# Gathering Key pages during attention and moving modulation pieces in an eight-core decoder layer

## The edit

The Key page gather moves from after the prompt's scores to the time when the pool chunk has been used, into that chunk's slot (E1). Piece 7 is summed on VectorE in the value stage, and pieces 5 and 6 take their turn there earlier. Pieces 10 and 11 are summed on VectorE in the MLP. Pieces 8 and 9 stay products of TensorE and move to the first LayerNorm. The slots and the order of the loads change with it: the first conv chunk now goes to slot E0, which the value weights hold until the end of the value stage. The down projection's sums lie in three PSUM banks.

```diff
-CHUNKS = ([("ada", j) for j in range(6)] + [("ada", 6), ("wq", 0), ("cv", 0), ("cv", 1), ("pl", 0), ("cv", 2)]
+
+ADA_IN_MLP = {10: 4, 11: 8}
+CHUNKS = ([("ada", j) for j in range(8)] + [("wq", 0), ("cv", 0), ("cv", 1), ("pl", 0), ("cv", 2)]
           + [("g", j) for j in range(6)]
-          + [("br", 1), ("br", 2), ("ada", 7), ("br", 0), ("ada", 8), ("wo", 0), ("ada", 9), ("wo", 1), ("ada", 10), ("ada", 11), ("gu", 0)]
-          + [c for i in range(1, FFC) for c in (("gu", i), ("dn", i - 1))] + [("dn", FFC - 1)])
+          + [("br", 1), ("br", 2), ("br", 0), ("wo", 0), ("wo", 1), ("ada", 8), ("ada", 9), ("gu", 0)]
+          + [c for i in range(1, FFC) for c in [("gu", i), ("dn", i - 1)] + [("ada", j) for j, n in ADA_IN_MLP.items() if n == i - 1]]
+          + [("dn", FFC - 1)])
 CHUNK_AT = {c: n for n, c in enumerate(CHUNKS)}
...
 FIRST_LOADS = [(("ada", 0), E0), (("ada", 1), E1), (("ada", 2), E0), (("ada", 3), E1)]
-LATER_LOADS = [(("ada", 4), E1), (("ada", 5), W1), (("ada", 6), E1), (("wq", 0), W1), (("cv", 0), E1), (("cv", 1), E0), (("pl", 0), L0),
-               (("cv", 2), E1), (("g", 0), E0), (("g", 1), L0), (("g", 2), E1), (("g", 3), L1), (("g", 4), E0), (("g", 5), L0),
-               (("br", 1), E1), (("br", 2), L1), (("ada", 7), E0), (("br", 0), L0), (("ada", 8), L2), (("wo", 0), L3),
-               (("ada", 9), E1), (("wo", 1), L1), (("ada", 10), E0), (("ada", 11), L0), (("gu", 0), L2)]
-MLP_LOADS = [(c, (L3, E1, L1, E0, L0, L2)[n % 6]) for n, c in enumerate(CHUNKS[CHUNK_AT["gu", 0] + 1:])]
+LATER_LOADS = [(("ada", 4), E1), (("ada", 5), W1), (("ada", 6), E1), (("ada", 7), W1), (("wq", 0), E1), (("cv", 0), E0), (("cv", 1), L0),
+               (("pl", 0), E1), (("cv", 2), E0), (("g", 0), L0), (("g", 1), E0), (("g", 2), L1), (("g", 3), L2), (("g", 4), L0),
+               (("g", 5), E0), (("br", 1), L1), (("br", 2), L2), (("br", 0), E1), (("wo", 0), L0), (("wo", 1), E0),
+               (("ada", 8), L3), (("ada", 9), L1), (("gu", 0), L2)]
+MLP_LOADS = [(c, (E1, L0, E0, L1, L2)[n % 5]) for n, c in enumerate([c for c in CHUNKS[CHUNK_AT["gu", 0] + 1:] if c[0] != "ada"])]
+MLP_LOADS.insert(3, (("ada", 10), L3))
+MLP_LOADS.insert(MLP_LOADS.index((("gu", 7), E0)) + 1, (("ada", 11), L3))
 LOADS, SLOTS = zip(*FIRST_LOADS, *LATER_LOADS, *MLP_LOADS)
...
-ADA_SUMMED = (4, 5, 6)
+ADA_SUMMED = (4, 5, 6, 7, 10, 11)
 ADA_SUMS = {j: 2 * KD * (n + 1) for n, j in enumerate(ADA_SUMMED)}
...
 V_EV = [4 + 3 * n for n in range(KD + 1)]
-ADA_IN_V = {22: 4, 42: 5, 62: 6}
+ADA_IN_V = {22: 4, 39: 5, 55: 6}
 ADA_T_LAG = 3
-ADA_BANKS = [(3, 2) if j in (7, 8) else (6, 7) for j in range(NADA)]
+ADA_ROWS = [(6, 0)] * 10 + [(3, 0)] * 2
+ADA_TRS = [(7, 0)] * 10 + [(3, P)] * 2
 NS = 2 * DS + 32
...
         R = Region(r_k, 2 * KB16)
-        kpage, vpage = R("kpage", [P, NPG, HALF]), R("vpage", [P, NPG, HALF])
+        kpage = Region(r_e + WVSZ, KB16)("kpage", [P, NPG, HALF])
+        vpage = Region(r_k + KB16, KB16)("vpage", [P, NPG, HALF])
         sg = Region(r_w1, KB16)("sg", [P, 3 * KD, N])
...
                     sp.wait_ge(s["kb_done"], 1)
-                elif i == L0 and CHUNK_BEFORE[c] is None or c == ("cv", 1):
+                elif i == L0 and CHUNK_BEFORE[c] is None or c == ("cv", 0):
                     sp.wait_ge(s["v_done"], KD + 1)
-                elif i == L1 and CHUNK_BEFORE[c] is None:
+                elif i in (L1, L2) and CHUNK_BEFORE[c] is None:
                     sp.wait_ge(s["s_done"], H)
-                elif i in (L2, L3) and CHUNK_BEFORE[c] is None:
+                elif i == L3 and CHUNK_BEFORE[c] is None:
+                    sp.wait_ge(s["ov_done"], 1)
+                elif c == ("br", 0):
                     sp.wait_ge(s["ss_done"], 1)
-                    sp.wait_ge(s["ov_done"], 1)
                 sp.dma_start(chunk_view(c), a[c[0]][c[1]]).then_inc(slot_in[i], 16)
...
             pool.dma_start(out["u_own"], u[:, :, :]).then_inc(s["out_u"], 16)
+            pool.wait_ge(*used("pl", 0))
+            for g in range(NPG):
+                pool.indirect_dma_start(kpage[:, g, :], None, a["cache_k"],
+                                        bass.IndirectOffsetOnAxis(ap=offs[:, g:g + 1], axis=0)).then_inc(s["kpg_in"], 16)
             pool.wait_ge(s["pext_done"], 5)
...
             pool.wait_ge(slot_in[SLOT["g", 3]], 16 * SLOT_TURN["g", 3])
-            for g in range(NPG):
-                pool.indirect_dma_start(kpage[:, g, :], None, a["cache_k"],
-                                        bass.IndirectOffsetOnAxis(ap=offs[:, g:g + 1], axis=0)).then_inc(s["kpg_in"], 16)
-            pool.wait_ge(slot_in[SLOT["g", 5]], 16 * SLOT_TURN["g", 5])
             pool.indirect_dma_start(vpage[:, :, :].rearrange("p g n -> p (g n)"), None, a["cache_v"].rearrange("(r j) n -> r (j n)", j=NPG),
...
             pool.wait_ge(s["vec_in"], 16)
+            G.tensor_scalar(aln[:, :], vec[:, V_L1G:V_L1G + 2 * KD], ALPHA, None, ALU.mult).then_inc(s["ab_done"], 1)
             for i in range(KD // 2):
...
                 G.tensor_tensor(lnA[:, 2 * i:2 * i + 2, :], mod[:, j, 0:2, :], g1, ALU.mult).then_inc(s["ab_done"], 1)
-            G.tensor_scalar(aln[:, :], vec[:, V_L1G:V_L1G + 2 * KD], ALPHA, None, ALU.mult).then_inc(s["ab_done"], 1)
...
             A.activation(et[:, :, :], et[:, :, :], ACT.Ln, bias=1.0).then_inc(s["e_done"], 1)
+            modrow_copy(7)
             act.wait_ge(s["vnew_done"], 3)
...
                     A.activation(sq[:, 2 * i:2 * i + 2, :], r[:, 2 * i:2 * i + 2, :], ACT.Square).then_inc(s["sq_done"], 1)
+                if n == 0:
+                    modrow_copy(8)
                 act.wait_ge(s["var_done"], n + 1)
...
             norm(0)
-            modrow_copy(11)
+            modrow_copy(9)
             for i in range(FFC):
...
                 A.activation(sil[i % 2][:, :, :], pair(4 + 2 * (i % 2), N), ACT.Silu).then_inc(s["sil_done"], 1)
+                for j, n in ADA_IN_MLP.items():
+                    if n == i - 1:
+                        modrow_copy(j)
             norm(1)
...
-            def ada_sums(j):
+            def ada_sums(j, steps=range(2 * KD)):
...
                 dve.wait_ge(slot_in[SLOT["ada", j]], 16 * SLOT_TURN["ada", j])
-                if j == 6:
-                    dve.wait_ge(*used("ada", 4))
-                for i in range(2 * KD):
+                if j >= 6:
+                    dve.wait_ge(*used("ada", j - 2 if j < 10 else j - 4))
+                for i in steps:
                     k, c = i // 2, i % 2
...
             modulation(5)
+            ada_sums(7)
             modulation(6)
...
             V.tensor_tensor(zt[:, :, :], zt[:, :, :], et[:, :, :], ALU.subtract).then_inc(s["nl_done"], 1)
+            modulation(7)
             V.tensor_tensor(sel[:, :, :], ident[:, 0:H, None].to_broadcast([P, H, P]),
...
                 branch(n)
-                if n == 8:
-                    modulation(7)
-            modulation(8)
...
                 residual(k, pair(k // 2, N)[:, k % 2, :], G1, ax, "r_done")
-                if k == 5:
-                    modulation(9)
             dve.wait_ge(s["r_done"], 2 * KD)
             centre(0)
-            dve.wait_ge(s["ab_done"], KD // 2 + 1)
             divide(0)
+            modulation(8)
             for k in range(KD):
-                if k == 2:
-                    modulation(10)
+                if k == 4:
+                    modulation(9)
+                dve.wait_ge(s["ab_done"], max(3, k // 2 + 2))
                 if k % 2 and k + 1 < KD:
...
                 V.tensor_scalar(h2[:, k, OWN:N], r[:, k, OWN:N], lnA[:, k, 1:2], lnB[:, k, 1:2], ALU.mult, ALU.add).then_inc(s["h2_done"], 1)
-            modulation(11)
             for i in range(FFC):
...
                 V.tensor_tensor(ff[i % 2][:, :, :], pair(5 + 2 * (i % 2), N), sil[i % 2][:, :, :], ALU.mult).then_inc(s["ff_done"], 1)
+                for j, n in ADA_IN_MLP.items():
+                    if n in (i, i + 1):
+                        ada_sums(j, range(KD) if n == i + 1 else range(KD, 2 * KD))
+                    elif n == i - 1:
+                        modulation(j)
             dve.wait_ge(s["x1_done"], KD)
...
                     pe.wait_ge(s["vb_ev"], 2)
+                if j == 11:
+                    pe.wait_ge(s["mod_done"], 11)
+                b, at = ADA_ROWS[j]
                 w = taken(("ada", j))
...
                     for g in range(4):
-                        m = mm(ps[32 * g:32 * g + 2, 6, 0:P], rowsel[:, 1 - c:3 - c], x[:, g * P:(g + 1) * P], start=c == 0, stop=c == 1)
+                        m = mm(ps[32 * g:32 * g + 2, b, at:at + P], rowsel[:, 1 - c:3 - c], x[:, g * P:(g + 1) * P], start=c == 0, stop=c == 1)
                 m.then_inc(s["w_used"], 1)
...
             pe.wait_ge(s["own_mod"], 1)
-            gemm(("wq", 0), 4, own, (0, 1), "q_done", ([("v_ev", V_EV[KD - 2])], []))
+            gemm(("wq", 0), 4, own, (0, 1), "q_done", ([("v_ev", V_EV[KD - 2])], []),
```

(75 more changed lines are left out.)

## The program it belongs to

```python
mod = silu(c) @ ada_w + ada_b                 # 1024 -> 6*1024; six vectors
sh1, sc1, g1, sh2, sc2, g2 = split(mod, 6)
h = x * (1 + sc1) + sh1
z = h @ w_in                                  # q, k, v, forget, conv (3), pool, gates (3*1024)
att = forgetting_attention(q, [k_past, k], [v_past, v])   # the sample's past comes from paged caches
merged = (gate0 * (att @ w_br_attn) + gate1 * (conv_out @ w_br_conv)
          + gate2 * (pool_out @ w_br_pool))
x = LN1(alpha * x + g1 * (merged @ w_o))
h2 = x * (1 + sc2) + sh2
a, b = split(h2 @ w_gate_up, 2)               # FF = 2816
x = LN2(alpha * x + g2 * ((silu(a) * b) @ w_down))
```

## Where the time went without the edit

| | before |
|---|---|
| median time, us | 451.03 |
| time of the profiled execution, us | 452.79 |
| its span, slowest core, us | 451.0 |
| spans of the 8 cores, us | 440.0 to 451.0 |
| TensorE busy | 423.3 us, 94% |
| VectorE busy | 165.7 us, 37% |
| ScalarE busy | 90.8 us, 20% |
| GpSimd busy | 56.6 us, 13% |
| HBM over the span | 242 GB/s |

### Its profile

The page is one execution under the profiler, slowest core; times in us unless marked ns, Lnnn a source line. Parts: engine busy times, 40 slices in busy tenths (PEclk is TensorE's granted clock), DMA queues, the critical chain, the costliest instruction groups (busy, mean ns, idle before and its releaser), DMA issues.

```text
span 451.0 us, 8851 instructions; the slowest of 8 cores (440.0 to 451.0 us)
## 1 busy us (share of the span) xinstructions
PE 423.3 (94%) x3938; PEld 402.7 (89%) x3938; DVE 165.7 (37%) x334; ACT 90.8 (20%) x195; POOL 56.6 (13%) x86
## 2 busy tenths in 40 slices
PE   3879999999999999999959999999999999999993
PEld 2769999999999999789946999998999999999992
DVE  0328719999526565765001013323500000000025
ACT  1426625201134121321112120003000000000013
POOL 0002003042530016005210000100400000000000
PEclk9999999999999999999996999999999999999998
DMA  7999952533459789257998589999999998884001
GB/s 194 277 334 324 335 165 103 187 119 126 154 211 315 232 286 323 81 159 242 306 338 291 179 279 342 328 336 337 341 338 360 374 336 294 282 290 163 1 1 49
DMA packets 13910, 109.72 MB, mean 243 GB/s; under 512 B 3144, under 2 KB 3856, under 8 KB 7344
## 3 DMA queue, kind: packets, MB, share of 16 engines
q1 hardware_dynamic: 11088, 103.52, 68.2%
q0 software_dynamic: 976, 4.85, 3.4%
q10 hardware_dynamic: 1808, 0.78, 0.7%
HBM read 107.37 MB, written 1.75 MB: 242 GB/s over the span
## 4 chain that ended last, share of the span: by engine, by line
PE 85%; DMA 5%; DVE 4%; issue 3%; SPq 1%; ACT 1%; DVEq 0%; ACTq 0%
PE ps L1255 27%; PE ps L1453 16%; PE ps L1219 11%; PE ps L1465 9%; DMA hx<-in_x 5%; PE ps L1072 3%; PE ps L1131 2%; PE ps L1438 2%; PE ps L1133 2%; PE ps L1132 2%; PE ps L1110 1%; DVE negmax L895 1%; PE ps L1111 1%; PE ps L1419 1%; PE ps L1402 1%
## 5 line engine op out<-in xcount | busy, mean ns | idle before, releaser
L1255 PE MATMUL ps<-hown,slot 128*128 128x136 f32 (+2 forms) x704 | 86.1, 284 | 0.0
L1255 PEld LDWEIGHTS ps<-hown,slot 128*128 128x128 f32 x704 | 85.0, 192 | 0.3 <-issue 0.2
L1453 PE MATMUL ps<-h,slot 128*128 128x136 f32 x640 | 75.8, 279 | 0.0
L1453 PEld LDWEIGHTS ps<-h,slot 128*128 128x128 f32 x640 | 74.9, 190 | 0.0
L1027 DVE TENSOR_TENSOR ff<-ps,sil 128x272 f32<-128x272 f32 x11 | 4.9, 442 | 106.3 <-PE ps L1453 103.1
L1465 PE MATMUL ps<-ff,slot 128*128 128x136 f32 x352 | 42.6, 279 | 0.0
L1465 PEld LDWEIGHTS ps<-ff,slot 128*128 128x128 f32 x352 | 41.6, 190 | 0.0
L1072 PE MATMUL ps<-slot,ct 128*2 128x128 f32 x576 | 19.3, 284 | 7.6 <-DMA slot<-in_ada 7.6
L1219 PE MATMUL ps<-wvhi,hhi 128*128 128x260 f32 x128 | 26.3, 286 | 0.0
L682 ACT ACTIVATE sil<-ps 128x272 f32<-128x272 f32 x11 | 4.4, 397 | 107.6 <-PE ps L1453 100.3
L1219 PE MATMUL ps<-wvhi,hlo 128*128 128x260 f32 x128 | 25.4, 280 | 0.0
(11 more groups left out here) (251 smaller groups left out, 614.0 us busy)
## 6 DMA issues: line engine op xcount, KB each, us to landing
slot<-in_ada SPq DMA_DIRECT2D x11, 2048.0 KB, 18.8
slot<-in_gu SPq DMA_DIRECT2D x11, 2048.0 KB, 13.4
slot<-in_g SPq DMA_DIRECT2D x6, 2048.0 KB, 11.1
slot<-in_dn SPq DMA_DIRECT2D x11, 1024.0 KB, 11.2
slot<-in_cv SPq DMA_DIRECT2D x3, 2048.0 KB, 10.7
slot<-in_br SPq DMA_DIRECT2D x3, 2048.0 KB, 14.8
hx<-in_x SPq DMA_DIRECT2D x8, 516.0 KB, 23.5
slot<-in_wo SPq DMA_DIRECT2D x2, 2048.0 KB, 18.1
```

The costliest lines, as they stand in the source:

```text
L1255: m = mm(o, w[:, k, t * P:(t + 1) * P], x[:, k, :], start=k == 0, stop=k == depth - 1)
L1453: m = mm(ps[:, b, (t % 2) * N:(t % 2 + 1) * N], w[:, k, t * P:(t + 1) * P], h2[:, k, :], start=k == 0, stop=k == KD - 1)
```

## Expected

TensorE was taken to bound the kernel. From 443 us, the level of cores that don't wait: 443 - 4.9 + 0.8 + 0.5 + 1.5 = 441, put at 440.0 us for a possible profit from the emptier queue; range 435.5 to 446.0.

## Measured

New time over old: 1.0255, so slower.

The changed kernel takes 461.91 us (median of 4 runs, 461.14 to 471.28) where 451.03 had been measured; the ratio to the kernel before is 1.0255, with a 95% interval of 1.0205 to 1.0304. It is slower, where faster was forecast. A second comparison on another chip, with 10 runs of it, gave 460.2 against 454.02 us (19 runs): 1.0091 (1.0046 to 1.0135), which is slower too, but by less than 2%. The size of the loss differs, the sign doesn't. The ratios leave out slow executions, two of four before (478.67 and 479.55 us) and one of four after in the first comparison, one of 19 and four of ten in the second, where the medians without them are 453.9 and 458.5 us.

The account below looks back on a forecast made before the run.

Parts of the forecast that it names:

- the Key gather leaves a crowded stretch: At the sample attention on the slowest core: 4.95 us wait and about 4.7 us of lost clock speed go, 9.6 us.
- four modulation pieces leave TensorE's path: Pieces 7 to 10 and half of 11 cost 8.4 us on the path before, 3.5 us afterwards: 4.9 us less.
- the first conv chunk comes a little late: After the value stage: chunk wanted at 140.0 us, landing at 142.3 us; 1.5 us added to the sum.
- the sum's start: 443 us, from the level of cores passing the sample attention without waiting, put near 441 to 443 us.
- the sum's silence on the small transfers: Around the first scores: the sum had no term for the mask or small state transfers, only the conv chunk's 1.5 us.
- the gather can cost something beside the softmax: In the attention: the gather might open a 5 us wait with a clock fall, leaving 450 us; no separate chance given.
- The 0.8 us that the prediction gave back around the first LayerNorm: Around the first LayerNorm: 0.8 us lost because piece 10 had hidden part of the residual sums there.
- The short product for piece 5: Piece 5's rows come three steps earlier than VectorE's sums end: 0.5 us lost.
- The strongest way to the other side: Late conv chunk or gather beside the softmax opens a 5 us wait, clock falls on every core: 10 us back, 450 us.
- A chance of 0.04 for slower: Whole kernel: chances given were 0.66 for faster by over 2%, 0.30 for within 2%, 0.04 for slower.

## Afterwards

### Why the prediction was wrong

The prediction said 440.0 us, because the Key gather leaves a crowded stretch (9.6 us on the slowest core), four modulation pieces leave TensorE's path (4.9 us), and the first conv chunk comes a little late (1.5 us lost). The kernel took 461.9 us. **The main cause is the block mask.** It is a transfer of 32 KB (`blk`) that the first attention scores need. It came so late that TensorE stood 15.4 us on the slowest core. With the small state transfers ahead of it issued in the value stage, and nothing else altered, the changed kernel fell from 460.2 to 451.1 us on one chip (7.4 us instead of 9.1 if the changed kernel is taken at 458.5 us, the other median of the section on the result), and TensorE no longer waited at the first scores on any core. That is more than the whole loss against the kernel before, which took 454.0 us there. It is not all of the miss: 451.1 us still lies above the forecast's range, which ended at 446.0. What makes up the rest is in the points on the sum's start, the conv chunk and the gather, and in what follows them.

- *The step that failed is the sum's silence on the small transfers.* It had no term for the mask or for what stands ahead of it, and so took their cost as nothing. The prediction asked of each weight chunk whether it comes in time, and took the moved conv load as a matter of that chunk alone. It didn't ask what else flies beside it. With the conv chunk held back, the weights fill the DMA engines almost without a pause from 136 to 168 us. The sample's states, 34 KB in about a thousand pieces, then took 32.5 us in place of 13.6, and the mask behind them in their queue 29.8 us. With the states out of its way the mask passed in 4.5 to 7.4 us beside the same weights. In the kernel before VectorE already stood 2.4 us for this mask at no cost; that was the warning. With only the conv load moved in the old kernel, TensorE waited 5.9 to 7.2 us for the mask on four cores. That kernel took 463.2 us against 455.5, but its slowest core waited for the conv chunk and at the sample's scores, so this time does not price the mask.
- *That ScalarE issues the mask later was not the cause.* With ScalarE's copy of modulation piece 7 put behind the small transfers, and not ahead of them, the mask went out as early as before, and TensorE waited 2.0 to 16.5 us for it on seven cores.
- *The sum's start was too low.* It began at 443 us, the level of the cores that don't wait at the sample's scores. The spans of those five cores were 440.0 to 444.4 us, and the time of that execution was 1.8 us above its longest span (452.79 against 451.0), so the level was about 446 us.
- *The late conv chunk was foreseen, its size about right.* The prediction had the first conv chunk land 2.3 us after TensorE wants it, and took 1.5 us. The wait was 2.3 to 2.7 us on four cores, 0.8 on one and none on three. What it does to the clock was priced at zero. On core 4 the granted clock was 0.72 from 144 to 150 us behind a wait of 2.6 us, which is up to another 6 x 0.28 = 1.7 us; on core 1 a wait of 2.7 us left it at 1.00.
- *The gather gained what was forecast, and cost what the sum left out.* The prediction gave the gather moved into the attention 9.6 us on the slowest core. The wait of 4.95 us at the sample's scores and the slow stretch behind it went, and that core got back 9.6 us there. That the gather can cost something beside the softmax was named only as a rival, with no term in the sum: TensorE waits 1.4 to 4.7 us in the attention instead of 1.1. With the gather put back late, in the kernel whose states load early, it waited 1.1 again, but the whole took 462.7 us instead of 451.1.
- *The modulation pieces gained what was forecast.* The prediction took four of them off TensorE's path for 4.9 us. The slowest core got 7.0 us between the branches and the MLP, less 1.4 in the MLP and 0.9 for piece 7: 4.7 us. The other seven cores agree: 48.7 us instead of 55.9 to 56.0 up to the MLP, 125.0 instead of 123.6 in it. The 0.8 us that the prediction gave back around the first LayerNorm did not show. The short product for piece 5, which the prediction moved up, waited 0.6 us for VectorE's sums (0.5 forecast).
- *The strongest way to the other side* was a wait of 5 us from a late conv chunk or the gather, with the clock falling behind it, at 450 us. The form was right: a wait of several us, and the clock at 0.50 and 0.62 until 180 us. The transfer and the size were wrong: the wait was the mask's, 15.4 us long. A chance of 0.04 for slower was too small for a change that reorders every load.

Without the late mask the kernel is still at 451.1 us and not at 440. On that run's eight cores TensorE waited up to 2.9 us for the conv chunk, and on two cores 5.0 and 5.8 us in the attention; these were the slowest cores, with spans of 449.3 and 449.9 us. The two cores with at most 0.2 us for the chunk and 1.7 us in the attention had spans of 436.8 and 438.2 us. On the die where VectorE started 4.5 to 6.0 us late the four spans were 441.4 to 449.9 us, on the other 436.8 to 444.8. How much each of these is worth in the slowest core's time wasn't isolated.

### What to carry to other kernels

When a weight load is moved, list every other transfer in flight at the new time, the small ones too, with what waits for each; here a thousand small pieces passed in numbers only where the big queue paused, 939 of them in 2 us. Issue such transfers as soon as their target is free, so that the next pause of the weights finds them in their queue, and not ahead of one that the critical path needs. The time is that of the slowest core, so ask of a new wait how large it is on the worst of the eight.

### What the runs showed that was not expected

- 34 KB in about a thousand pieces of 8 and 60 bytes took 6.9 and 7.6 us in the value stage, where one chunk of weights was in flight and ended, 13.3 and 13.6 us beside 4 MB of weights that ran out, and 20.1 and 32.5 us beside weights that hardly paused. While weights filled the engines, one small piece went for each packet of weights (161 and 162 in 8 us).
- A transfer of 32 KB in large pieces passed in 4.5 to 7.4 us beside the same weights, once no small pieces were ahead of it in its queue.
- The landing of one transfer differs widely between cores that run the same program: in one execution of the changed kernel TensorE waited between 0 and 15.4 us for the same mask.
- While GpSimd issued the Key gather, VectorE on core 6 began the instruction that needs the third conv chunk's product 4.3 us after TensorE had finished it (198.44 against 194.2 us), and the weights' queue, which waits for the same chunk, went on in the same moment. VectorE started 4.2 to 6.0 us late in all five profiled executions with the early gather, on the four cores of one die and not of the other; which die differed. With the gather late no core did. The cause stays open.
